# Toeplitz state matrices, a reordered first stage and evenly spread state chunks in a hybrid decoder layer

## The edit

Wb was the masked product of two float32 matrices (WaT and Wpp, with inverse powers QQ), plus D on the diagonal, made on VectorE from PSUM. It now comes from K, the response of each group to one step: K[k] = C ab^k bb for k = 0 to 7, with D added to K[0] by a small matmul against the identity. ScalarE copies K to bfloat16, and 16 transfers put shifted copies of it into Wb, whose lower blocks are zeroed once. C times the powers 0 to 8 (CP) is computed once; its columns from power 1 on are copied by ScalarE into Wc. WaT is bfloat16 and its 8 transposes go to one bank. GpSimd takes over the decayed initial states of the samples (h0).

In the first stage x has 11 buffers (9 before), loads and evacuations are reordered, and the q tiles of the samples and their panels move into the pool stage, one for each place. The pool channels are taken in another order (PC), the longest window first and the shortest last. The first hist load is issued ahead of the gathers of U. The chunks begin at other places. The POOL queue now loads gate panels in the order of the tiles.

```diff
-BASE = [k / 3 for k in (1, 22, 35, 48, 61, 74, 100, 114)]
+BASE = [k / 3 for k in (1, 16, 33, 49, 62, 75, 103, 122)]
+PC = [6, 7, 4, 5, 2, 3, 0, 1]
...
-    xs = place(MB, [9, 1024])
+    xs = [place(MB + 4096 * k, [1024]) for k in range(9)] + [place(BEND - 2048 - 8192 + 4096 * k, [1024]) for k in range(2)]
 def pe_prog(E):
...
+        ones('M0')
         u_first('S')
-        ones('M0')
         for mc in range(1, 8):
             u_tile('S', mc)
-        for mc in range(8):
-            q_sample(mc)
...
                 p = BASE[ch]
                 yield p
-                E.wait_ge(pool.s, pool.at('Wpp', ch))
+                E.wait_ge(pool.s, pool.at('WaT', ch))
+                b = bk.claim(E, 'Wa', ch)
                 for ri in range(2):
-                    b = bk.claim(E, 'Wa', ch, ri)
                     for j in range(4):
-                        i = E.transpose(bank(b)[:, j * 128:(j + 1) * 128], WaT[:, ri, j, :], identf)
-                    i.then_inc(pe.s, pe.tick('Wa', ch, ri))
-                for h in range(2):
-                    b = bk.claim(E, 'Wb', ch, h)
-                    for gg in range(4):
-                        j, q0 = gg, h * 64
-                        o = bank(b)[:, gg * 128:(gg + 1) * 128]
-                        E.matmul(o, WaT[q0:q0 + 64, 0, j, :], Wpp[q0:q0 + 64, 0, j, :], start=True, stop=False)
-                        i = E.matmul(o, WaT[q0:q0 + 64, 1, j, :], Wpp[q0:q0 + 64, 1, j, :], start=False, stop=True)
-                    i.then_inc(pe.s, pe.tick('Wb', ch, h))
+                        i = E.transpose(bankb(b)[:, (ri * 4 + j) * 128:(ri * 4 + j + 1) * 128], WaT[:, ri, j, :], identb)
+                i.then_inc(pe.s, pe.tick('Wa', ch))
+                E.wait_ge(pool.s, pool.at('CP', ch))
+                b = bk.claim(E, 'K', ch)
+                for j in range(4):
+                    o = bank(b)[0:32, j * 128:(j + 1) * 128]
+                    E.matmul(o, bd[:, 0, j, :], CP[:, 0, j, 0:128], start=True, stop=False)
+                    E.matmul(o, bd[:, 1, j, :], CP[:, 1, j, 0:128], start=False, stop=False)
+                    i = E.matmul(o[:, 0:16], identf[0:32, 0:32], ssmin[ch % 2][0:32, 384 + 16 * j:400 + 16 * j], start=False, stop=True)
+                i.then_inc(pe.s, pe.tick('K', ch))
...
                 yield p + 4.0
-                E.wait_ge(pool.s, pool.at('Wc', ch))
-                E.wait_ge(dve.s, dve.at('Wb', ch))
+                E.wait_ge(kdl.s, kdl.at(ch))
+                E.wait_ge(act.s, act.at('HpS', ch))
...
         def memory():
             for j in range(8):
+                yield U_POOL + j + 1 / 3
+                q_sample(j)
 def act_prog(E):
...
+                cp(Ksb.rearrange("p j c -> p (j c)"), bank(bk.of('K', ch))[0:32, :], 'Ksb', ch)
+                bk.free(act, 'K', ch)
+                yield p + 2 / 3
+                if ch > 0:
+                    E.wait_ge(pe.s, pe.at('Y', ch - 1, 3))
+                E.wait_ge(pool.s, pool.at('CP', ch))
+                cp(Wc, CP[:, :, :, 16:144], 'Wc', ch)
+                cp(Hprev[:, :, :, 128:144], ssmin[ch % 2][:, 256:384].rearrange("p (r j s) -> p r j s", r=2, j=4, s=16), 'HpS', ch)
 def dve_prog(E):
...
-                for h in range(2):
-                    E.wait_ge(pe.s, pe.at('Wb', ch, h))
-                    dv = s4(dt1.rearrange("p j c -> p (j c)"), 4, 128)
-                    tt(dv, s4(bank(bk.of('Wb', ch, h)), 4, 128), bc_at(maskf, 1, 4), ALU.mult)
-                    bk.free(dve, 'Wb', ch, h)
-                    for gg in range(4):
-                        g = 2 * gg + h
-                        stt(Wb[:, g, :], identf, Dsp[:, ch * 8 + g:ch * 8 + g + 1], dv[:, gg, :], ALU.mult, ALU.add, 'Wb', ch, after=None if gg == 0 else 0)
...
-            k = c // 2
+            k = 3 - c // 2
 def pool_prog(E):
...
-        E.wait_ge(act.s, act.at('piece', 'P1', 7))
-        for j in range(8):
-            load(I['wq'][j], 'qs', j)
...
                 f_r, f_i = power(PP, 0, 9), power(PP, 1, 9)
+                tt(v4(qa9, 9), f_r, bc_at(c_r, 2, 9), ALU.mult)
+                tt(v4(qb9, 9), f_i, bc_at(c_i, 2, 9), ALU.mult)
+                tt(CP[:, 0], qa9, qb9, ALU.subtract)
...
         def memory():
             for j in range(8):
+                yield U_POOL + j + 1 / 3
+                load(I['wq'][j], 'qs', j)
 def sp_prog(E):
...
         for i in range(2):
             x_in('S', i)
-        for i in range(7):
+        for i in range(8):
             x_in('M0', i)
-            u_out('P0', i)
-        u_out('P0', 7)
+            u_out(E, 'P0', i)
         for mc in range(3):
-            u_out('P1', mc)
-        x_in('M0', 7)
-        for mc in range(3, 8):
-            u_out('P1', mc)
-        for i in range(8):
+            x_in('M1', mc)
+        for mc in range(8):
+            u_out(E, 'P1', mc)
+        for i in range(3, 8):
             x_in('M1', i)
...
+        def toeplitz():
+            for ch in range(8):
+                yield BASE[ch] + 0.2
+                E.wait_ge(act.s, act.at('Ksb', ch))
+                if ch == 0:
+                    E.wait_ge(pool.s, pool.at('Wb0'))
+                else:
+                    E.wait_ge(pe.s, pe.at('Y', ch - 1, 3))
+                for s_ in range(8):
+                    for g2_ in range(2):
+                        dst = Wb[s_ * 16:(s_ + 1) * 16, g2_:8:2, s_ * 16:128]
+                        E.dma_start(out=dst, in_=Ksb[g2_ * 16:(g2_ + 1) * 16, :, 0:128 - 16 * s_]).then_inc(kdl.s, kdl.tick(ch, by=16))
...
         def pooling():
             for c in range(8):
-                yield U_POOL + c + 0.1
+                yield U_POOL + c - (0.1 if c == 0 else -0.1)
...
-                E.dma_start(out=hist, in_=I['hist'][c]).then_inc(hil.s, hil.tick(c, by=16))
+                E.dma_start(out=hist, in_=I['hist'][PC[c]]).then_inc(hil.s, hil.tick(c, by=16))
```

More of the change, by code:

```diff
@@ L119, in emit @@
         ('w1', [64, 128, 2048]), ('w2', [64, 128, 2048]), ('ck', [16, 128, 2048]), ('cv', [16, 128, 2048]),
-        ('ssmin', [8, 128, 384]), ('hist', [8, 128, 256]),
+        ('ssmin', [8, 128, 448]), ('hist', [8, 128, 256]),
     ]:
@@ L179, in emit @@
     rc = Region(0, 4 * KB)
[L180 to L185, removed]
+    consts = rc([416])
+    bgate, pscale, glub = consts[:, 0:48], consts[:, 48:56], consts[:, 56:64]
+    icnt = consts[:, 64:128].rearrange("p (k s c) -> p k s c", k=4, s=8, c=2)
+    g1, g2, gf, gm = (consts[:, 128 + 16 * k:144 + 16 * k] for k in range(4))
+    identf = consts[:, 192:320]
+    ar, ai, ldt = consts[:, 320:352], consts[:, 352:384], consts[:, 384:416]
     bgh, glubh = rc([48]), rc([8])
@@ L214, in emit @@
     HpF = rb([2, 32])
-    ssmin = [rb([384]) for _ in range(2)]
+    ssmin = [rb([448]) for _ in range(2)]
     zg_off = rb.off
-    WaT, Wpp = rb([2, 4, 128]), rb([2, 4, 128])
-    ptmp = rb([2, 4, 128])
+    CP, ptmp = rb([2, 4, 144]), rb([2, 576])
+    WaT = rb([2, 4, 128], BF16)
+    bb, nC, bd = rb([2, 4, 16]), rb([2, 4, 16]), rb([2, 4, 32])
     tab = rb([2, 4, 128])
@@ L251, in emit @@
     rp = Region(zg_off, late)
-    th, lr, Em, einv, t1, t2, t3, sn, cs_, den, fr, fi, xr, irho = (rp([32]) for _ in range(14))
+    th, lr, Em, t1, t2, t3, sn, cs_, den, xr, irho = (rp([32]) for _ in range(11))
     pw2 = rp([2, 32])
@@ L290, in emit @@
     cst, idl = count('consts'), count('ident')
-    xld = [count('x%d' % k) for k in range(9)]
+    xld = [count('x%d' % k) for k in range(11)]
     wul = [count('wu%d' % k) for k in range(8)]
@@ L294, in emit @@
     rng = [count('ring%d' % k) for k in range(NRING)]
-    pwl, ssl, uld = count('poolw'), [count('ssm%d' % k) for k in range(2)], count('u_in')
+    pwl, ssl, uld, kdl = count('poolw'), [count('ssm%d' % k) for k in range(2)], count('u_in'), count('toeplitz')
     zw, zr = count('z_out'), count('z_in')
@@ L347, in slot_of, with u_out @@
         return old.get(('slot',) + key, 0)
+    UE = {}
+    for G in ORDER[0:5]:
+        for mc in range(8):
+            UE[G, mc] = len(UE)
+    def u_out(E, G, mc):
+        k = UE[G, mc]
+        E.wait_ge(*((dve.s, dve.at('ue', G, mc)) if G in ('P0', 'P1') else (act.s, act.at('ue', G, mc))))
+        c0 = {'P0': 0, 'P1': 0, 'M0': 128, 'M1': 128, 'S': 256}[G]
+        s0 = 4 if G in ('P1', 'M1') else 0
+        ns, nc_ = (8, 16) if G == 'S' else (4, 128)
+        dst = bass.AP(uscr.tensor, mc * 128 * 2176 + s0 * 272 + c0, [[2176, 128], [272, ns], [1, nc_]])
+        uw[k % NU].n = 16 * (k // NU)
+        E.dma_start(out=dst, in_=ustg[k % NU][:, 0:ns * nc_].rearrange("p (s c) -> p s c", s=ns, c=nc_)).then_inc(uw[k % NU].s, uw[k % NU].tick(k, by=16))
     def pe_prog(E):
@@ L781, in u_evac @@
             bk.free(act, 'u', G, mc)
[L782 to L793, removed]
+            u_out(E, G, mc)
         E.wait_ge(dve.s, dve.at('ones'))
@@ L814, in act_prog @@
             piece('M0', i)
-        for mc in range(2):
-            u_evac('S', mc)
         root('M0')
-        for mc in range(2, 8):
+        for mc in range(8):
```

(111 more changed lines are left out.)

138 lines of the change are left out of this document (55 added, 83 removed), and 2 rows, old and new, of the table I.

## The computation

```python
def decoder_layer(x, ...):
    xn = rmsnorm(x, norm1_g)
    z = xn @ w_in                       # [pool 1024 | ssm 1024 | q 1024 | 3 gates x 2048]
    y_pool, pool_new = pool_mixer(...)  # trailing means over 2/4/8/16 positions, minus x, per-group linear
    y_ssm, hr, hi = s5_mixer(...)
    y_xa = memory_cross_attn(q, mem_k, mem_v, xa_wo)
    merged = gates[0] * y_pool + gates[1] * y_ssm + gates[2] * y_xa
    x = x + merged @ w_out
    x = x + square(relu(rmsnorm(x) @ mlp_w1)) @ mlp_w2

def s5_mixer(u, ...):                   # 64 groups of 16 channels, 64 complex states each
    ab = exp(dt * A)                    # diagonal
    bb = (ab - 1) / A * B               # ff * B
    h[t] = ab * h[t-1] + bb @ u[t]      # complex, by group
    y[t] = Re(C @ h[t]) + D * u[t]
    out = (gelu(y) * sigmoid(gelu(y) @ glu_w + glu_b)) @ ssm_proj
```

## Baseline

| | |
|---|---|
| time, median of 3 | 2408.05 us (2404.56 to 2414.57) |
| profiled execution | 2411.32 us |
| span of its slowest core | 2409.8 us (the others from 2386.5) |
| PE / PEld busy | 2193.1 us (91%) / 1182.5 us (49%) |
| DVE / ACT / POOL busy | 973.8 (40%) / 513.9 (21%) / 502.1 us (21%) |
| DMA mean rate | 91 GB/s |
| DMA busy share, 0 to 60, 60 to 120, 120 to 180 us | 0.97, 0.95, 0.52 |
| mean granted TensorE clock of that core | 0.953 |

### Its profile

The page is one execution under the profiler, slowest core; times in us unless marked ns, Lnnn a source line. Parts: engine busy times, 40 slices in busy tenths (PEclk is TensorE's granted clock), DMA queues, the critical chain, the costliest instruction groups (busy, mean ns, idle before and its releaser), DMA issues.

```text
span 2409.8 us, 39094 instructions; the slowest of 8 cores (2386.5 to 2409.8 us)
## 1 busy us (share of the span) xinstructions
PE 2193.1 (91%) x14258; PEld 1182.5 (49%) x14258; DVE 973.8 (40%) x1758; ACT 513.9 (21%) x1082; POOL 502.1 (21%) x744
## 2 busy tenths in 40 slices
PE   5686886887887799999999999999999999999997
PEld 2343553444443455555555545555555555555467
DVE  4673856456456366232223432222222222222257
ACT  4341331221213311121113321001100011001245
POOL 4735421445455032000000000000000000000100
PEclk9898997898989899999999999999999999999999
DMA  9956681566544215657434434444444344434613
GB/s 238 186 129 114 124 157 23 98 112 116 102 82 91 35 29 104 104 96 195 72 64 76 71 60 65 70 71 65 67 71 70 64 69 70 67 65 70 106 51 126
DMA packets 124747, 219.51 MB, mean 91 GB/s; under 512 B 59152, under 2 KB 77712, under 8 KB 124048
## 3 DMA queue, kind: packets, MB, share of 16 engines
q0 software_dynamic: 43488, 157.86, 39.0%
q1 hardware_dynamic: 64304, 56.79, 8.5%
q10 hardware_dynamic: 16768, 2.36, 0.6%
HBM read 354.80 MB, written 20.02 MB: 156 GB/s over the span
## 4 chain that ended last, share of the span: by engine, by line
PE 79%; DVE 10%; DMA 5%; issue 3%; SPq 1%; ACT 1%; DVEq 0%; ACTq 0%
PE ps L358 75%; DVE arena L1049 6%; DMA arena<-hist 2%; DMA arena<-xP 2%; DVE arena L1057 1%; ACT arena L720 1%; DVE arena L1239 1%; DVE arena L1069 1%; SPq L1760 1%; PE ps L386 1%; DMA arena<-uscr 1%; PE ps L512 0%; PE ps L480 0%; PE ps L479 0%; SPq L1795 0%
## 5 line engine op out<-in xcount | busy, mean ns | idle before, releaser
L358 PE MATMUL ps<-arena 128*128 128x128 bf16 (+3 forms) x12226 | 2012.0, 328 | 90.9 <-DVE arena L1049 81.8
L358 PEld LDWEIGHTS ps<-arena 128*128 128x128 bf16 (+1 forms) x12226 | 1048.5, 100 | 1027.5 <-issue 150.8
L720 ACT ACTIVATE arena<-arena 128x512 bf16<-128x512 f32 (+4 forms) x515 | 257.4, 535 | 999.5 <-DVE arena L1057 864.5
L1049 DVE TENSOR_TENSOR arena<-arena 128x512 f32<-128x512 f32 (+15 forms) x564 | 322.4, 588 | 134.6 <-ACT arena L724 51.7
L1530 POOL TENSOR_TENSOR arena<-arena 128x512 f32<-128x512 f32 (+5 forms) x392 | 306.7, 788 | 191.9 <-PE ps L449 47.6
L1057 DVE SCALAR_TENSOR_TENSOR arena<-ps,arena 128x512 f32<-128x512 f32 (+1 forms) x240 | 133.3, 557 | 447.7 <-PE ps L358 434.9
L720 ACT ACTIVATE arena<-ps,arena 128x512 f32<-128x512 f32 (+4 forms) x253 | 138.2, 560 | 618.5 <-PE ps L358 465.7
L1049 DVE TENSOR_TENSOR arena<-arena,ps 128x512 f32<-128x512 f32 (+2 forms) x216 | 110.6, 513 | 341.0 <-PE ps L358 340.0
L1521 POOL DMA_DIRECT2D arena<-w x120 | 63.3, 528 | 879.3 <-PE ps L358 869.5
L1057 DVE SCALAR_TENSOR_TENSOR arena<-arena,ps 128x512 f32<-128x512 f32 (+2 forms) x144 | 79.6, 553 | 340.7 <-PE ps L358 301.0
L1057 DVE SCALAR_TENSOR_TENSOR arena<-arena 128x128 bf16<-128x128 f32 (+3 forms) x216 | 129.4, 645 | 27.2 <-ACT arena L720 18.8
(11 more groups left out here) (62 smaller groups left out, 509.9 us busy)
## 6 DMA issues: line engine op xcount, KB each, us to landing
arena<-w POOLq DMA_DIRECT2D x128, 512.0 KB, 5.1
arena<-wg POOLq DMA_DIRECT2D x48, 512.0 KB, 6.2
arena<-xM SPq DMA_DIRECT2D x32, 512.0 KB, 8.4
arena<-wb POOLq DMA_DIRECT2D x24, 512.0 KB, 7.2
arena<-xP SPq DMA_DIRECT2D x16, 512.0 KB, 26.8
arena<-wq POOLq DMA_DIRECT2D x16, 512.0 KB, 9.2
arena<-ck POOLq DMA_DIRECT2D x16, 512.0 KB, 6.5
arena<-cv POOLq DMA_DIRECT2D x16, 512.0 KB, 6.9
```

The lines of the kernel that those rows point to most:

```text
L358: i = E.matmul(bank(b)[:, 0:n], lhs(kc), rhs(kc), start=kc == 0, stop=kc == kcs - 1)
L720: E.activation(out, in_, func, **kw).then_inc(act.s, act.tick(*key))
L1049: E.tensor_tensor(out, a, b, op).then_inc(dve.s, dve.tick(*key))
```

## Forecast, written ahead of the run

TensorE is almost gapless behind about 1000 us; ahead of that it waits for VectorE, transfers and their queue. Savings 15 + 18 + 7 + 15 + 17 = 72 us take 2408 to 2336 us, range 2295 to 2382 us.

## On the chip

Run time went up by 1.4%.

The changed kernel takes 2440.5 us (2438.9 to 2444.1), the kernel before 2408.4 us in the same comparison: a ratio of 1.014 (95% interval 1.012 to 1.016). The forecast was 2336 us.

What follows compares the result with a forecast made beforehand.

Steps and rivals of the forecast that it cites:

- an earlier first hist load: Pool stage: first hist load ahead of U's eight gathers, against waits of 29.0 and 18.6 us; 18 us saved for both.
- the short window last: Pool stage: the short window as the last one, in place of the longest, gives some 7 us more.
- The strongest way to the other side: Sync queue: sixteen copies and the moved chunk delay hist, U, outputs; 9 us per chunk, about 2425 us; slower 0.06.
- First stage: Chain waits of 9.5 us (u store issue) and 7.2 us (xM load): 15 of these 16.7 us saved.
- TensorE's products: States: Wb products cost TensorE 23.2 + 22.3 us; K has half as many full-width float32 multiplies; 15 us saved.
- Shorter waits for VectorE: Between 400 and 970 us TensorE waits for VectorE, 17.9 us at one copy of turned probabilities; 17 us saved in all.

## Review

### Why the prediction was wrong

The prediction looked for the saved work and for the waits named in the rows of before, summed 72 us and gave 2336 us. The kernel takes 2440.5 us, 1.4% more than before.

**The main cause of the slowdown.** GpSimd issues all weight loads, into a ring of 8 panels, in one stream with its matrix work. The change put this work for the next state chunk 1.67 and 3.33 places behind the start of the present one, in place of 2.7 and 5.34 (a place is one dense tile of TensorE). Each of the two pieces waits there for ScalarE's copy or VectorE's last step of the present chunk, which comes only about one place ahead; until then no load leaves, and TensorE waits for panels: on the slowest core 24.9 us for wb and 22.8 us for wq between 400 and 1000 us (42 to 49 us in sum over the cores), where the kernel before had 0 to 5.7 us for wq and nothing for wb. With the old distances put back into the changed kernel it took 2397.8 us, 42.7 us less, and the waits fell to 2.5 us for wq and none for wb on its slowest core. With the new distances put into the kernel before, and its gate panels loaded in the order of the tiles, that kernel took 2467.7 us (ratio 1.023, 1.018 to 1.028). The page The Big Picture of the Trainium skill (Trainium Architecture — The Big Picture, Inside one NeuronCore) says that each engine has its own instruction stream and that they meet only at semaphores; the trace agrees, with GpSimd idle for 81.9 us at one such wait ahead of its loads. Whether the wait of the matrices or that of the table does more was not separated.

**The step that failed.** The prediction gave no cost to the two distances, which the change moves in GpSimd's stream (the excerpt of the diff leaves these two lines out, the kernels have them). It had no term for GpSimd at all; the runs showed 43 us in its place. That GpSimd was less busy (460.0 us, 502.1 before) did not help, since its waits counted and not its work.

A second step failed beside it: an earlier first hist load was to shorten the pool stage by 18 us, and the short window last by 7 more. Even with the old distances put back, the way from the first transposes to the first sample score took 202.3 us in place of 173.7, so 29 us more where 25 less had been forecast. These 54 us are most of what that kernel, 11 us faster than before, lacks to the 72 us.

The strongest way to the other side named in the prediction was the sixteen copies blocking the sync queue, at 9 us for each of eight chunks. That it gave 2425 us, near the measured time, is luck: eight times 9 us is 72 us and leads from 2336 back to 2408 us, and the mechanism is smaller. In the kernel with the distances put back, leaving out 14 of 16 copies gave 12 us in all (2385.9 us), and so did moving those of the first two chunks behind the next hist load (2385.3 us); by the ratios, each in its own comparison, it is 16 to 17 us.

**Point by point, on the median core.**

- First stage, 15 us forecast: 8.5 us. The chain had 9.5 us at a u store's issue on the sync queue; in the changed kernel it has 8.7 us at such an issue on ScalarE's queue, so removing one wait from the chain uncovered another. The q tiles had left the stage as well.
- First waits for hist and U, 18 us: 21.2 us by the second value tile, so right in size there. But the next six places of the pool stage took 139.8 us in place of 86.8, and the gain was given back more than twice. An early first load moved the wait to the second: it took 29.1 us to land with the sixteen copies ahead of it, in the kernel with the distances put back.
- Short window last, 7 us, a size for which the prediction named no row: the tail of the pool stage is 11.8 us shorter. Putting the order of the windows back made the tail 3.3 us longer, so most of the 11.8 us has another source, such as the chunk moved ahead of it: with the old places of the chunks the tail was 36.9 us.
- TensorE's products, 15 us: 8.0 us. The 23.2 and 22.3 us of the two rows of before cannot be added, as these instructions overlap in the trace: counted once, the float32 products occupied TensorE for 28.0 us, now 23.4, and together with the transposes for 35.7 us, now 27.7.
- Shorter waits for VectorE, 17 us: VectorE lost 39 us of work, and with the distances put back the gates of the pool branch took 261.6 us in place of 300.9. With the chunks' places of before as well they took 281.8 us, so 20 of these 39 us belong to the even places. The other 19 us are near the term, with a part of TensorE's saving in them; what VectorE alone gave was not separated.

**What stays open.** The pool stage from the second to the eighth value tile costs 53 us more than before. On the median core TensorE is busy for 15 us more of it (97.4 us in place of 82.7) and idle for 39 us more. Taken back one by one: copies behind hist 14 us, q tiles 8 us, order of the windows nothing (2 us worse), the second chunk out of the stage 7 us (all with the old distances; with the new ones, taking the second chunk out made the stage 3 us longer). The new distances alone, in the kernel before, made this stretch 31 us longer, yet putting them back in the changed kernel did not shorten it (149.5 us), so the causes here do not add up. The landings of hist tell of the pace: eight loads through one buffer landed between 236.9 and 342.7 us before, and between 201.5 and 355.0 us in the kernel with distances and copies mended. There the second, third and sixth took 17.3, 18.7 and 26.8 us from issue to landing, in place of 6.9, 6.4 and 3.2 us. That these loads set the pace is argued from the times, and was not tried with a second buffer.

### What to carry to other kernels

Where an engine issues the loads of a ring in the same stream as its own work, each wait in that work is a wait of the ring: cost a change of its place by how far ahead of the consumer the wait ends, and compare that with what the ring holds and the latency of a load. A wait taken off the front of a stage is a gain only if the same resource does not gate the next step; look at the landings of all the loads through that buffer, not only at the first. When a change is a bundle, put its re-timings back one by one: here one pair of distances hid a kernel 0.5% faster than before, and 1.2% faster with the copies of two chunks moved behind a load. Before adding the busy times of two rows, see whether their instructions overlap.

### What the runs showed that I had not expected

- The sixteen copies of K, each of 16 partitions with at most 4 times 128 columns of bfloat16, occupied the sync engine for 12.0 to 18.1 us in the four batches looked at, 0.7 to 1.1 us each, with 10,240 packets more in the whole kernel (74,544 against 64,304 on that queue). The page DMA: Bandwidth & Descriptors of the Trainium skill (Issuing engines are not separate DMA queues) calls the time to initiate a transfer usually small beside the transfer itself; here it was not small. With the copies of the first two chunks behind the next hist load, the second hist load was issued 9.8 us earlier and landed 20.7 us earlier, and the kernel gained as much as by leaving 14 of 16 copies out.
- A hist load of 128 KB landed within 2.1 us in one place and after 26.8 us in another of the same kernel (medians of the cores).
- Two distances among the constants of GpSimd's stream moved the time by 43 us in one kernel, with no instruction added or taken away, and by 59 us in the other, where the order of the gate loads changed too. In the first, TensorE's busy time moved as well, from 2186.1 to 2170.7 us on the median core, with the granted clock going from 0.953 to 0.959: beside 27 us of idle time the waits went with 15 us of slower work.
